# Attention scores of twelve heads as three products of high and low parts, with key operations and inverse sums placed anew

**Trace summary.** One profiled execution on the slowest core, in us unless ns is written; L12 is line 12 of the kernel. 1 busy time (PEld: TensorE's weight loads), 2 busy tenths in 40 slices (PEclk: granted clock), 3 DMA queues, 4 the chain that ended last, 5 costly groups with the idle time before them and its releaser, 6 DMA issues.

```text
span 1688.8 us, 22701 instructions
## 1 busy us (share of the span) xinstructions
PE 1671.8 (99%) x8664; PEld 1378.6 (82%) x8664; DVE 971.8 (58%) x1682; ACT 716.8 (42%) x1219; POOL 713.4 (42%) x336
## 2 busy tenths in 40 slices
PE   9999999999999999999999999999999999999999
PEld 7887888888888788789888888889766888888887
DVE  4777899677966759433451351558774326217235
ACT  3433254244244755434332342476864333333332
POOL 4433202403303132534485485554721254844845
PEclk9999999999999999999999999999999999999999
DMA  9522235454545468314413414132201251342331
GB/s 254 102 76 86 64 117 161 125 152 125 169 123 159 131 229 291 100 62 125 142 46 113 149 40 148 38 100 73 76 1 38 75 162 62 88 149 63 93 125 56
DMA packets 241898, 189.61 MB, mean 112 GB/s; under 512 B 40576, under 2 KB 198912, under 8 KB 241792
## 3 DMA queue, kind: packets, MB, share of 16 engines
q1 hardware_dynamic: 239920, 182.79, 35.8%
q10 hardware_dynamic: 1872, 5.37, 0.9%
HBM read 168.73 MB, written 19.40 MB: 111 GB/s over the span
## 4 chain that ended last, share of the span: by engine, by line
PE 87%; DVE 7%; ACT 2%; issue 2%; POOL 1%; DMA 0%; DVEq 0%; ACTq 0%; POOLq 0%
PE ps L422 15%; PE ps L423 14%; PE ps L424 14%; PE ps L450 6%; PE ps L452 6%; PE ps L451 6%; PE ps L667 4%; PE ps L670 4%; PE ps L669 4%; PE ps L544 1%; PE ps L545 1%; PE ps L546 1%; PE ps L1106 1%; PE ps L1136 1%; DVE x_rows L2137 1%
## 5 line engine op out<-in xcount | busy, mean ns | idle before, releaser
L1333 POOL TENSOR_TENSOR w_lo<-w_raw,w_hi 128x1024 fp32r<-128x1024 f32 (+2 forms) x220 | 533.4, 2440 | 873.6 <-ACT w_hi L1514 831.0
L422 PE MATMUL ps<-a_hi,w_hi 128*128 128x512 f32 (+1 forms) x1184 | 442.1, 373 | 0.0
L423 PE MATMUL ps<-a_lo,w_hi 128*128 128x512 f32 (+1 forms) x1184 | 440.4, 372 | 0.0
L424 PE MATMUL ps<-a_hi,w_lo 128*128 128x512 f32 (+1 forms) x1184 | 440.4, 372 | 0.0
L1514 ACT ACTIVATE w_hi<-w_raw 128x1024 fp32r<-128x1024 f32 (+3 forms) x259 | 259.4, 1022 | 124.7 <-DMA w_raw<-in_ffn_w_gate_up_dram 42.9
L422 PEld LDWEIGHTS ps<-a_hi,w_hi 128*128 128x128 f32 x1184 | 223.0, 188 | 40.4 <-issue 1.9
L424 PEld LDWEIGHTS ps<-a_hi,w_lo 128*128 128x128 f32 x1184 | 223.0, 188 | 38.5
L423 PEld LDWEIGHTS ps<-a_lo,w_hi 128*128 128x128 f32 x1184 | 223.1, 188 | 38.3
L2709 DVE TENSOR_TENSOR ev<-ps,xh 128x512 f32<-128x512 f32 x44 | 30.4, 691 | 294.2 <-PE ps L424 250.3
L1333 POOL TENSOR_TENSOR side_lo<-side_raw,w_hi 128x1024 fp32r<-128x1024 f32 (+1 forms) x60 | 132.0, 2234 | 27.5 <-ACT w_hi L1514 27.5
L2651 DVE TENSOR_TENSOR x_rows<-x_rows,ps 128x512 f32<-128x512 f32 x96 | 64.2, 686 | 105.0 <-PE ps L670 104.7
(11 more groups left out here) (393 smaller groups left out, 2792.3 us busy)
## 6 DMA issues: line engine op xcount, KB each, us to landing
w_raw<-in_ffn_w_gate_up_dram SPq DMA_DIRECT2D x88, 512.0 KB, 3.8
w_raw<-in_w_up_dram SPq DMA_DIRECT2D x44, 512.0 KB, 4.0
w_raw<-in_w_in_dram SPq DMA_DIRECT2D x20, 512.0 KB, 4.6
w_raw<-in_w_down_dram SPq DMA_DIRECT2D x20, 512.0 KB, 3.8
side_raw<-in_ffn_w_down_dram SPq DMA_DIRECT2D x20, 512.0 KB, 5.7
w_raw<-in_ffn_w_down_dram SPq DMA_DIRECT2D x20, 512.0 KB, 3.3
s_records<-stage SPq DMA_DIRECT2D x16, 544.0 KB, 5.3
w_raw<-in_ssm_w_glu_dram SPq DMA_DIRECT2D x16, 512.0 KB, 4.6
```

The lines of the kernel that those rows point to most:

```text
L422: pe.matmul(bank, wh, xh_, start=first, stop=False)
L423: pe.matmul(bank, wh, xl_, start=False, stop=False)
L424: return pe.matmul(bank, wl, xh_, start=False, stop=last)
L1333: pool.tensor_tensor(lo, raw, w_hi[:, n % RING, 0:w].bitcast(F), ALU.subtract).then_inc(lo_made, 1)
```

**Starting point.**

| what | us |
|---|---|
| time, median of 3 (lowest, highest) | 1691.03 (1690.83, 1691.09) |
| the profiled execution's own time | 1690.65 |
| its span | 1688.8 |
| busy: TensorE matmul / weight load | 1671.8 / 1378.6 |
| busy: VectorE / ScalarE / GpSimd | 971.8 / 716.8 / 713.4 |

**Computes.**

```python
def causal_block_attention(q, k, v):
    ...
        s = jnp.einsum('bhqd,bhkd->bhqk', q_blk, k).astype(jnp.float32) * scale
        query_pos = blk_idx * Q_BLOCK + jnp.arange(Q_BLOCK)
        s = jnp.where(key_pos[None, :] <= query_pos[:, None], s, NEG_INF)
        p = jax.nn.softmax(s, axis=-1).astype(v.dtype)
        return jnp.einsum('bhqk,bhkd->bhqd', p, v)
```

**Change tried.** Heads 0 to 3 keep their float32 scores. From head 4 on, ScalarE writes each turned query twice, once rounded (`lq_hi`) and once as float32, VectorE does so with the keys, and GpSimd subtracts to make the low parts (`query_low`, `keys_low`); TensorE makes each score tile as high x high, high x low and low x high. Before tile 0 of a split head TensorE waits for a count of GpSimd's subtractions. GpSimd makes the low parts of keys 4, queries 4 and 5 and keys 6 between head groups 2 and 3, those of queries 6 and 7 behind group 3, and those of heads 8 to 15 after four weight chunks, two heads after each. VectorE's key operations, two per pair before in even heads, are four in odd heads, between the masks. Keys and queries are transposed in other places of the loop. The spread of the inverse sums over a tile moves from VectorE to ScalarE.

```diff
--- before.py
+++ after.py
@@ -70,6 +70,7 @@
 PI_IN = float(np.nextafter(np.float32(np.pi), np.float32(0)))
 LATENT_ORDER = [(0, 0), (0, 1), (1, 0), (0, 2), (0, 3)] + [(1, c) for c in range(1, 4)]
 KDEEP = 4
+SPLIT_HEADS = 4
 N_CONST, N_TURNED, N_PARAM = 13, 8, 7
 XC = 2
 WARM = 10
@@ -216,6 +217,11 @@
         nrm = scratch("nrm", [P, 3, 3, HC, TT * HN], F, 89.5)
         rot = scratch("rot", [P, 2, NH, ROPE // 2], F, 104.25)
         lq_t = scratch("lq_t", [QK, 2, SEQ], F, 64)
+        lq_lo = scratch("lq_lo", [QK, 2, SEQ], R, 64)
+        lq_hi = scratch("lq_hi", [QK, 2, SEQ], R, 68)
+        lk_lo = scratch("lk_lo", [QK, KDEEP, SEQ], R, 56)
+        lk_hi = [scratch(f"lk_hi{i}", [QK, KDEEP // 2, SEQ], R, (92, 108.25)[i]) for i in range(2)]
+        kt_slot = lambda h: (lk_hi[h % KDEEP // 2][:, h % 2, :], lk_lo[:, h % KDEEP, :], lk_t[:, h % KDEEP, :])
         k_rope = rot[:, 0, 0:2 * TT, :].rearrange("p (t a) c -> p t (a c)", t=TT)
         TRI = P * TT * (TT + 1) // 2
         tri = lambda t: slice(P * t * (t + 1) // 2, P * (t + 1) * (t + 2) // 2)
@@ -296,10 +302,13 @@
         group_rows = sem("group_rows")
         qk_rows = sem("qk_rows")
         key_rope_made = sem("key_rope_made")
+        rope_high = sem("rope_high")
+        heads_low = sem("heads_low")
         pool_step = sem("pool_step")
         max_ready = sem("max_ready")
         prob_ready = sem("prob_ready")
         sum_inverse = sem("sum_inverse")
+        inverse_made = sem("inverse_made")
         o_scaled = sem("o_scaled")
         x_first = sem("x_first")
         x_in = [sem(f"x_in{i}") for i in range(KT // XC)]
@@ -353,6 +362,9 @@

         def rows_of(w, k0, kn, c0, cn):
             return w[k0 * P:(k0 + kn) * P, c0:c0 + cn].rearrange("(k p) c -> p k c", p=P)
+
+        def low_count(h):
+            return 4 * ((h - SPLIT_HEADS) // 2) + 3 + h % 2

         def pool_out(h):
             return xh[:, h // 2, (h % 2) * HALF:(h % 2) * HALF + HALF]
@@ -1074,19 +1086,29 @@
                     rows_by_tile(("kv_b", c), mla_w_kv_b_2, a_hi, a_lo, KVR // P, c * HALF, HALF, 2,
                                  wait_t=(lambda t: kv_split + t + 1) if c == 0 else None)

-            def head_turn(h):
+            def rows_normed(h):
                 pe.wait_ge(qk_rows, 2)
                 if h >= HN:
                     pe.wait_ge(group_rows, h // HN)
+
+            def query_turn(h):
+                rows_normed(h)
                 b = open_bank(("qt", h))
                 for t in range(TT):
                     m = pe.transpose(b[0:QK, t * P:t * P + P], q_n[:, t, h, :], ident[:, :])
                 close_bank(("qt", h), m)
+
+            def key_turn(h):
+                rows_normed(h)
+                b = open_bank(("kt", h))
+                for t in range(TT):
+                    m = pe.transpose(b[:, t * P:t * P + P], k_n[:, t, h:h + 2, :], ident[:, :])
+                close_bank(("kt", h), m)
+
+            def head_turn(h):
+                query_turn(h)
                 if h % 2 == 0:
-                    b = open_bank(("kt", h))
-                    for t in range(TT):
-                        m = pe.transpose(b[:, t * P:t * P + P], k_n[:, t, h:h + 2, :], ident[:, :])
-                    close_bank(("kt", h), m)
+                    key_turn(h)

             def key_rope_turn():
                 pe.wait_ge(key_rope_made, 1)
@@ -1102,9 +1124,18 @@
                         pe.wait_ge(*freed[bank_no[("kt", h)]])
                     if h == 0:
                         pe.wait_ge(*freed[bank_no["key_rope"]])
-                b = open_bank(("sc", h, t), freed_by=(prob_ready, h * TT + t + 1))
-                m = pe.matmul(b[:, 0:(t + 1) * P], lq_t[:, h % 2, t * P:t * P + P],
-                              lk_t[:, h % KDEEP, 0:(t + 1) * P], start=True, stop=True)
+                b = open_bank(("sc", h, t), freed_by=(prob_ready, h * TT + t + 1))[:, 0:(t + 1) * P]
+                rows, cols = slice(t * P, t * P + P), slice(0, (t + 1) * P)
+                if h < SPLIT_HEADS:
+                    m = pe.matmul(b, lq_t[:, h % 2, rows], lk_t[:, h % KDEEP, cols], start=True, stop=True)
+                else:
+                    if t == 0:
+                        pe.wait_ge(heads_low, low_count(h))
+                    q_hi, q_lo = lq_hi[:, h % 2, rows], lq_lo[:, h % 2, rows]
+                    k_hi, k_lo, _ = kt_slot(h)
+                    pe.matmul(b, q_hi, k_hi[:, cols], start=True, stop=False)
+                    pe.matmul(b, q_hi, k_lo[:, cols], start=False, stop=False)
+                    m = pe.matmul(b, q_lo, k_hi[:, cols], start=False, stop=True)
                 close_bank(("sc", h, t), m)

             def head_probs(h, t):
@@ -1159,9 +1190,13 @@
                         pair_out(h // 2 - 1)
                     if t == 0 and h == 0:
                         head_turn(2)
+                    if t == 0 and h >= 2 and h + 2 < NH:
+                        query_turn(h + 2)
                     head_probs(h, t)
-                    if t == 1 and h and h + 2 < NH:
-                        head_turn(h + 2)
+                    if t == 1 and h == 1:
+                        query_turn(3)
+                    if t == 1 and h % 2 and h + 3 < NH:
+                        key_turn(h + 3)
                     if t == TT - 1 and h % 2:
                         inverses(h // 2)
             rows_product(("w_o", 0), mla_w_o_2[0], a_hi, a_lo, KT, 0, HALF, 2, wait_k=lambda k: pair_split + k + 1,
@@ -1285,6 +1320,24 @@
                 step(rope_chunk(pool, c, q_rot[:, 0, :, :, :, :], step))
                 rope = q_n[:, :, rows, NOPE:]
                 pool.tensor_tensor(rope, rope, inverse(2, c, ROPE), ALU.mult).then_inc(group_rows, 1)
+
+            def query_low(h):
+
+                pool.wait_ge(*freed[bank_no[("qt", h)]])
+                s_ = h % 2
+                pool.tensor_tensor(lq_lo[:, s_, :], lq_t[:, s_, :], lq_hi[:, s_, :].bitcast(F), ALU.subtract)\
+                    .then_inc(heads_low, 1)
+
+            def keys_low(h):
+
+                pool.wait_ge(*freed[bank_no[("kt", h)]])
+                n = NOPE
+                if h < SPLIT_HEADS + KDEEP:
+                    pool.wait_ge(rope_high, 2)
+                    n = QK
+                for i in range(2):
+                    hi, lo, raw = (a[0:n] for a in kt_slot(h + i))
+                    pool.tensor_tensor(lo, raw, hi.bitcast(F), ALU.subtract).then_inc(heads_low, 1)

             def make_decays(b_):

@@ -1331,11 +1384,23 @@
                 if n in side_of:
                     lo, raw = side_lo[:, side_of[n], 0:w], side_raw[:, side_of[n], 0:w]
                 pool.tensor_tensor(lo, raw, w_hi[:, n % RING, 0:w].bitcast(F), ALU.subtract).then_inc(lo_made, 1)
-                if n == chunks_at[("q_b", HC - 1, 0)] + 1:
+                first = chunks_at[("q_b", HC - 1, 0)] + 1
+                if n == first:
                     pool.wait_ge(trig_ready, 1)
-                    for c in range(1, HC):
-                        head_group(c)
-                    pool.wait_ge(sum_inverse, HC - 1)
+                    head_group(1)
+                    head_group(2)
+                    keys_low(4)
+                    query_low(4)
+                    query_low(5)
+                    keys_low(6)
+                    head_group(3)
+                    query_low(6)
+                    query_low(7)
+                if first <= n < first + 4:
+                    for h in range(8 + 2 * (n - first), 10 + 2 * (n - first)):
+                        if h % 2 == 0:
+                            keys_low(h)
+                        query_low(h)

         @block.sync
         def _(sp):
@@ -1886,8 +1951,13 @@

             def q_turned(h):

-                release(("qt", h), act.activation(lq_t[:, h % 2, :], at(("qt", h))[0:QK, :], ACT.Copy,
-                                                  scale=gcol[0:QK, 0:1]))
+                b = at(("qt", h))[0:QK, :]
+                if h >= SPLIT_HEADS:
+                    act.activation(lq_hi[:, h % 2, :], b, ACT.Copy, scale=gcol[0:QK, 0:1])
+                release(("qt", h), act.activation(lq_t[:, h % 2, :], b, ACT.Copy, scale=gcol[0:QK, 0:1]))
+                if h in (2, 3):
+                    act.activation(lk_hi[h - 2][NOPE:QK, :, :], lk_t[NOPE:QK, 2 * (h - 2):2 * (h - 1), :], ACT.Copy)\
+                       .then_inc(rope_high, 1)

             def key_rope_rows():

@@ -1943,6 +2013,12 @@
                 for t in range(2):
                     if h + 1 < NH:
                         exponentials(h + 1, t)
+                if h % 2:
+                    act.wait_ge(inverse_made, h // 2 + 1)
+                    if h > 1:
+                        act.wait_ge(*closed(("inv", h // 2 - 1)))
+                    inv = st[:, 32:40].rearrange("p (i t) -> p t i", i=2).unsqueeze(3).to_broadcast([P, TT, 2, VD])
+                    act.activation(inv_b[:, :, :, :], inv, ACT.Copy).then_inc(sum_inverse, 1)
                 if h + 2 < NH:
```

(31 more changed lines are left out.)

**Estimate beforehand.** The prediction took the attention loop's chain before the next head's scores as the bound: head 6's wait adds 6.8 us, five pairs give back 5 x (0.9 - 0.4) + 10 x 0.15 = 4.0, sum +2.8: 1693.7 us, range 1688.5 to 1699.0.

**Outcome.** The edit cost 1.2% of the run time.

| | us | ratio to before, 95% interval |
|---|---|---|
| before, median (lowest, highest) | 1691.06 (1690.83, 1691.26) | |
| changed, median (lowest, highest) | 1710.63 (1709.47, 1713.66) | 1.0119 (1.0101, 1.0136) |

The change makes the kernel 1.2% slower, 19.6 us. The profiled execution took 1709.47 us, with a span of 1707.7 us against 1688.8 us.

What follows compares the result with a forecast made beforehand.

Steps and rivals of the forecast that it cites:

- One long wait of head 6 on GpSimd: At head 6's start TensorE waits for its query low part behind group 3, ready about 1235.9 us: 6.8 us later than before.
- Key operations taken off the chain give 0.9 us per pair: In even heads, moving VectorE's key operations out of the stretch before the next head's scores saves 0.9 us per pair.
- New ScalarE and GpSimd work eats 0.4 us per pair: Ahead of each split head's scores, a second ScalarE copy and a GpSimd subtraction cost an estimated 0.4 us per pair.
- Split products save 0.15 us per head: On TensorE, three split products of 512 columns take 0.69 us against 0.86; narrow tiles gain little; 0.15 us saved per head.
- The rival that was named: Pairs behind the wait run at TensorE's own 10.1 us, five repay it: not slower, about 1689 us; no separate chance given.

**Why the prediction was wrong.**

It said 1693.7 us, within 1688.5 to 1699.0; measured were 1710.63 us. It added one wait of head 6, 6.8 us, to the time before and let the five pairs of heads behind it give back 4.0 us (its sum of +2.8 us on 1691.0 us is 1693.8). Measured, head 6 started 10.9 us late, and the stretch from there to the product with w_o, which follows the attention loop, lost another 8.0 us. So, of the 16.9 us by which it was wrong, 4.1 us lie in the wait and 12.0 us in what was forecast of the pairs and of what follows them.

**The main cause.** The 19.6 us have two parts of nearly equal size. One is the order of GpSimd's work: the low part of the queries of head 6 stood behind all of head group 3 (the norms and rotation of four heads' rows), TensorE waited 8.3 us and its clock fell. With that group moved into GpSimd's idle time alone, the kernel took 1701.5 us, 9.1 us less. The other is that a pair of heads takes 12.8 us in place of 11.6, since VectorE's and ScalarE's queues, both made longer by the second copies (ScalarE's by the spread of the inverse sums too), each stand before the product of the pair's probabilities and values (the pair's output). With the second copies of queries and keys left out as well, a pair took 11.67 us and the kernel 1692.5 us, another 9.1 us less; 5.6 us of these lie in the five pairs from head 4 to head 14. What is left is 1.4 to 1.6 us, and nearly all of it is lost behind the pairs: from head 14 to the product with w_o that kernel takes 15.3 us, the kernel before 13.9 us.

**One long wait of head 6 on GpSimd: right, and 4.1 us too small.** The prediction read it from the order of the program and the trace's durations: ready at 1235.9 us, 6.8 us later than head 6 started before. Head 6 started at 1240.06 us, 10.9 us later. Group 3 itself took 9.9 us against the 10.0 forecast. What was missed lies ahead of it: the low parts of keys 6 ended at 1228.9 us and not at 1224.7. They waited for VectorE's last copy of these keys, which the prediction put at about 1222 us and which ended at 1226.3 us. The low part of queries 5 ahead of them came late too: ScalarE's copy let it start only at 1223.94 us. The Trainium skill ("PSUM — Partial Sum Buffer", section "Engine vs sequencer instructions") says that the queues of ScalarE, VectorE and GpSimd are strictly first in, first out. The trace agrees: GpSimd stood idle for 6.0 us with group 3 ready behind that low part.

**The price of the clock: not in the sum.** The granted clock was 0.53 in the 4 us behind the wait. The pair from head 6 to 8 took 13.78 us where the next took 12.79, so the low clock behind the wait, and whatever else differs in that pair, cost about 1.0 us on top of the wait's own length.

**Key operations taken off the chain give 0.9 us per pair: wrong, and the step that failed.** The change moves VectorE's operations on the turned keys out of the even head, where they stood between the pair's output and the next head's scores, and the prediction booked that as a gain. The stretch from the end of the pair's output to the end of its split did shrink, from 3.5 us (1237.07 to 1240.59 us) to 2.3 us (1264.54 to 1266.88 us). But from there to the end of the next output the pair now takes 10.46 us, where it took 8.08 us (1240.59 to 1248.67). The prediction counted what left one stretch, and took TensorE's work as what fills the other. In the odd head VectorE now has four key operations in a row with masks and copies, and the last of them frees the PSUM bank that the even head's first probabilities take, ahead of the output. With 0.5 us more on VectorE (the spread of the inverse sums back there) a pair took 13.3 us, and with ScalarE's second query copy left out those probabilities waited 0.95 us for that last key operation and the pair stayed at 12.81 us; VectorE's queue sets the pair.

**New ScalarE and GpSimd work eats 0.4 us per pair: right in sign, too small for ScalarE's part.** With the former step and the products the sum said -0.8 us per pair; it was +1.2 us. ScalarE's queue, with a spread and a second query copy more, is only 0.3 us shorter than VectorE's: leaving the key copies out took a pair to 12.47 us, leaving the query copy out left it at 12.81 us, leaving both out brought it to 11.67 us. GpSimd, the engine with most new work (7.3 us per pair in place of 1.9), does not set the pair: it still had 6.4 us to do where the pair took 11.67 us.

**Split products save 0.15 us per head: not found.** By the starts in TensorE's timeline, the three products of 512 columns take 0.78 us to the next instruction where the two float32 passes took 0.86, and those of 384 columns 0.61 against 0.65. At 256 columns, ahead of the output, it is 0.53 against 0.53, and at 128 columns 0.36 against 0.23. The products of 128 columns start 0.11 to 0.14 us apart, hardly closer than the 0.12 us between the second and third of 256. The first product of a wider tile takes some 0.1 us more than the next, so the forecast 0.69 us for 512 columns was too low. The four tiles of a head add up to 2.28 us against 2.27: nothing is saved. Only TensorE's modelled busy time per pair is less, 11.22 us in place of 11.43, while the pair takes longer.

**The rival that was named,** that pairs would run at TensorE's own 10.1 us and pay for the whole wait, was further off: even with both second copies left out a pair took 11.67 us. It too left out what the odd head's queues would do.

**What to carry to other kernels.**

When an operation is moved off a chain, add up the whole queue of the engine that keeps it, from one loop point to the same point in the next turn, and look for what its last operation releases; a PSUM bank used in turn ties it to whatever is written there next. Where two queues of nearly equal length meet, shortening one of them alone gains little or nothing: leaving out the second query copy brought 0.0 us per pair, the second key copies 0.35 us, both 1.15 us. Put a long block of background work into the idle gaps of an engine that works in order, not between a short operation and the engine that waits for it; that alone was worth 9.1 us here.

**What the runs showed of the hardware.**

In this kernel waits of TensorE cost more than their length. Behind the 8.3 us wait the granted clock was 0.53 for 4 us, and 128-column products of the split scores started 0.21 us apart instead of 0.12. The clock fell behind smaller gaps too. With head group 3 moved early and the spread back on VectorE it was 0.84 in one stretch of 11 us, and the pair in it cost 1.7 us more than its neighbours; the waits named by the timeline in the 20 us before were 1.2 us or less each. With group 3 moved alone it was 0.53 in the 3 us at the start of the w_o product. With the second query copy left out as well it was 1.00 there, and a wait of 0.81 us some 11 us earlier had shrunk to 0.23 us; the kernel took 2.2 us less with no change in the pairs, 1.2 us of it ahead of that product. Which gaps bring the clock down was not tried.
